# Two sums of squares of a middle phase: added elementwise ahead of one product each, instead of eight products each

## What was changed

In the back phase of the last layer ScalarE makes the squares of final_g * x for each tile behind the ones of x, GpSimd adds those of tiles 0 to 6 in between its subtractions, and VectorE adds the last. In the middle phase `sum_x` is one product over that sum, and ScalarE's squares at its start and in job 1 are gone. GpSimd adds the 8 tiles of squares of the memory in its turns 3, 4 and 5, and `sum_mem` is one product.

```diff
--- before.py
+++ after.py
@@ -1358,6 +1358,7 @@
         self.un, self.x_sq = at(106, "un", 4, S), at(106, "x_sq", 2, S)
         self.conv, self.taps = at(88, "conv", 4, S), at(132, "taps", FT, 8)
         self.next_sq = at(106, "next_sq", 2, S)
+        self.gain_sq, self.gain_sum = at(110, "gain_sq", 2, S), T.gain_sum
 
 
 def back_phase(nc, T, f, q, stale, layer, R, y_ret, y_sg, B, Q, late, gain):
@@ -1447,8 +1449,19 @@
                 beneath(last)
                 low(2 * i + 3)
                 beneath(end)
+            def add_gain_square(m):
+
+                pool.wait_ge(f["gain_squared"], m + 1)
+                if m > 1:
+                    pool.wait_ge(f["gain_added"], m - 1)
+                nc.gpsimd.tensor_tensor(B.gain_sum, B.gain_sq[:, 0, :] if m == 1 else B.gain_sum, B.gain_sq[:, m % 2, :],
+                                        ALU.add).then_inc(f["gain_added"], 1)
+
             for n in range(OUTS + 2, BACK_JOBS):
                 low(n)
+                m, part = divmod(n - DOWNS, 3)
+                if final and m >= 2 and part == 1:
+                    add_gain_square(m - 1)
             for t in range(2):
                 pool.wait_ge(f["done"], BACK_JOBS - 1 + t)
                 next_low(nc, T, pool, t)
@@ -1691,6 +1704,14 @@
                     act.wait_ge(f["x_summed"], 2)
                 square = B.next_sq if n > m else B.x_sq
                 nc.scalar.activation(square[:, m % 2, :], xT[:, m, :], ACT.Square).then_inc(f["x_squared"], 1)
+
+            def square_gain(m):
+
+                if m >= 2:
+                    act.wait_ge(f["gain_added"], max(1, m - 2))
+                nc.scalar.activation(B.gain_sq[:, m % 2, :], xT[:, m, :], ACT.Square,
+                                     scale=T.g2[:, GCOLS["final_g"][0] + m:GCOLS["final_g"][0] + m + 1]).then_inc(
+                                         f["gain_squared"], 1)
 
             def high_u(m):
 
@@ -1763,6 +1784,8 @@
                 nc.scalar.activation(h_hi[:, m, :], xT[:, m, :], ACT.Identity, scale=T.ng[:, m:m + 1]).then_inc(
                     f["z_hi"], 1)
                 square_x(m, KD + m)
+                if final:
+                    square_gain(m)
 
         @block.vector
         def _(dve):
@@ -1911,6 +1934,10 @@
                                                op1=ALU.subtract).then_inc(f["z_lo"], 1)
                 if 1 <= m <= KD - 2:
                     add_square(m, KD + m)
+            if final:
+                dve.wait_ge(f["gain_squared"], KD)
+                dve.wait_ge(f["gain_added"], KD - 2)
+                nc.vector.tensor_tensor(B.gain_sum, B.gain_sum, B.gain_sq[:, (KD - 1) % 2, :], ALU.add)
 
 
 def swap_halves(sync, out, x, sem):
@@ -2098,9 +2126,9 @@
 TAPS_FIRST, TAPS_STEPS = 6, 15
 BAND = 3 * P + S
 MID_SEMS = ("w_full*2 w_hi w_lo done took*2 tables_loaded band_loaded conv_loaded mem_loaded clock "
-            "x_squared x_summed first_rooted both_summed both_rooted r_ready x_scaled "
+            "x_summed first_rooted both_summed both_rooted r_ready x_scaled "
             "angles tables scaled_tables swapped*2 half_rotated cos_done rotated r_turned r_taken "
-            "mem_hi mem_lo mem_squared mem_summed mem_rooted mem_turned mem_taken "
+            "mem_hi mem_lo mem_squared mem_sq_added mem_summed mem_rooted mem_turned mem_taken "
             "scored masked maxed exped normed_act inverted normed swung swung_act swung_dve summed "
             "a_kept a_squared a_added a_total a_rooted a_hi a_lo early_lo "
             "gate_scaled gate_sig tapped conv_done conv_summed centred var_summed conv_rooted conv_scaled conv_silu "
@@ -2314,10 +2342,21 @@
                 nc.gpsimd.tensor_tensor(B.a_sum[:, :], B.a_sum[:, :], B.sq[:, :], ALU.add).then_inc(f["a_added"], 1)
                 pool.wait_ge(f["a_added"], g)
 
+            def add_mem_square(k):
+
+                pool.wait_ge(f["mem_squared"], k + 1)
+                if k > 1:
+                    pool.wait_ge(f["mem_sq_added"], k - 1)
+                nc.gpsimd.tensor_tensor(B.mem_sq[:, 0, :], B.mem_sq[:, 0, :], B.mem_sq[:, k, :], ALU.add).then_inc(
+                    f["mem_sq_added"], 1)
+
             pool.sem_inc(f["w_lo"], 2)
             for n in range(MID_JOBS):
                 if 2 <= n + 1 < MID_JOBS:
                     low(n + 1)
+                if n in (3, 4, 5):
+                    for k in range(*((1, 4), (4, 6), (6, KD))[n - 3]):
+                        add_mem_square(k)
                 if n - 1 in TURNED:
                     times_cos(n - 1)
                 if summed_pair(n):
@@ -2419,11 +2458,10 @@
                 columns(n, T.ps[t][:, :], hi, lo, range(2, KD), True, True)
                 columns(n, T.ps[2 + t][:, :], hi, lo, range(2), True, True).then_inc(f["done"], 1)
 
-            def sum_x(k):
-
-                pe.wait_ge(f["x_squared"], k + 1)
-                nc.tensor.matmul(T.ps[3][:, :], T.ones[:, :], B.x_sq[:, k % 4, :], start=(k == 0),
-                                 stop=(k == KD - 1)).then_inc(f["x_summed"], 1)
+            def sum_x():
+
+                nc.tensor.matmul(T.ps[3][:, :], T.ones[:, :], T.gain_sum[:, :], start=True, stop=True).then_inc(
+                    f["x_summed"], 1)
 
             def turn_r():
 
@@ -2435,11 +2473,9 @@
 
             def sum_mem():
 
-                for k in range(KD):
-                    pe.wait_ge(f["mem_squared"], k + 1)
-                    mm = nc.tensor.matmul(T.ps[4][:, 0:MEM_LEN], T.ones[:, :], B.mem_sq[:, k, :], start=(k == 0),
-                                          stop=(k == KD - 1))
-                mm.then_inc(f["mem_summed"], 1)
+                pe.wait_ge(f["mem_sq_added"], KD - 1)
+                nc.tensor.matmul(T.ps[4][:, 0:MEM_LEN], T.ones[:, :], B.mem_sq[:, 0, :], start=True,
+                                 stop=True).then_inc(f["mem_summed"], 1)
 
             def turn_mem():
 
@@ -2597,8 +2633,7 @@
             def between(n):
 
                 if n == 1:
-                    for k in range(KD):
-                        sum_x(k)
+                    sum_x()
                 if n == 5:
                     turn_r()
                 if n == 6:
@@ -2782,13 +2817,6 @@
                 elif CROSS <= n < CROSS_OUT:
                     nc.scalar.copy(B.q[:, n - CROSS, :], bank[:, :]).then_inc(f["took"][t], 1)
 
-            def square_x(k):
-
-                if k >= 4:
-                    act.wait_ge(f["x_summed"], k - 3)
-                nc.scalar.activation(B.x_sq[:, k % 4, :], xT[:, k, :], ACT.Square, scale=gain("final_g", k)).then_inc(
-                    f["x_squared"], 1)
-
             def split_mem():
 
                 act.wait_ge(f["mem_loaded"], 16)
@@ -2879,8 +2907,6 @@
                 nc.scalar.copy(M.tile(M.h_hi, k), T.ps[2 + k % 3][:, :].rearrange("p (m c) -> p m c", m=4)).then_inc(
                     f["tile_hi"], 1)
 
-            square_x(0)
-            square_x(1)
             for n in range(MID_JOBS):
                 act.wait_ge(f["done"], n + 1)
                 frees_both = n in V_JOBS or (MEM_V <= n < OUT_2 and n % 2 == 1)
@@ -2890,8 +2916,6 @@
                 if not frees_both:
                     take(n)
                 if n == 1:
-                    for k in range(2, KD):
-                        square_x(k)
                     root("first_rooted", 0, B.r1[:, :], T.ps[6][:, :], 1.0 / D, EPS)
                     act.wait_ge(f["both_summed"], 1)
                     root("both_rooted", 0, B.r[:, :], B.r[:, :], 1.0 / D, EPS)
@@ -3012,7 +3036,7 @@
 
             def combine_roots():
 
-                dve.wait_ge(f["x_summed"], KD)
+                dve.wait_ge(f["x_summed"], 1)
                 dve.wait_ge(f["first_rooted"], 2)
                 link(nc.vector.tensor_tensor(B.r[:, :], T.ps[3][:, :], B.r1[:, :], ALU.mult))
                 nc.vector.tensor_tensor(B.r[:, :], B.r[:, :], B.r1[:, :], ALU.mult).then_inc(f["both_summed"], 1)
```

More of the change, by code:

```diff
@@ L1263 @@
              "y_hi y_lo sig_done added m_hi m_lo x_added x_squared sq_added x_summed norm_rooted "
-             "sg_gated u_hi u_lo scaled taps_loaded gate_taken val_taken conv_done silu_done made gains_made z_hi z_lo")
+             "sg_gated u_hi u_lo scaled taps_loaded gate_taken val_taken conv_done silu_done made gains_made z_hi z_lo gain_squared gain_added")
 BACK_ORDER = (1, 2, 0)
@@ L1369, in back_phase @@
     nxt = T.sems["next"]
+    final = layer == DEPTH - 1
     y_rw = R.y
@@ L1970, in resident_parts @@
     T.ng2 = over(nc, next_home(nc) + 133 * 1024, "next_gains", 2 * KD)
+    T.gain_sum = over(nc, next_home(nc) + 98 * 1024, "gain_sum", S)
     T.next_hi_home = next_home(nc) + 114 * 1024
@@ L2136, in __init__ @@
         self.pos, self.ang = at(40, "pos", S, dt=mybir.dt.int32), at(42, "ang", S)
-        self.turns, self.x_sq, self.inv = at(44, "turns", S), at(46, "x_sq", 4, S), at(54, "inv", 2)
+        self.turns, self.inv = at(44, "turns", S), at(54, "inv", 2)
```

## The program it belongs to

```python
def rmsnorm(x, g):
    return x * lax.rsqrt(jnp.mean(x * x, axis=-1, keepdims=True) + EPS) * g

x = first_block(...)                  # ends in: return rmsnorm(x, final_g)
# second block
h = rms_norm(x, mix_norm_g)           # x is already normed and scaled by final_g
u = h @ w_in                          # conv gate, q, k, v
...
m = rms_norm(mem, mem_norm_g)         # mem: 256 rows of width 1024
k, v = m @ w_k, m @ w_v
```

## Baseline

| | |
|---|---|
| median of 3 runs | 2836.72 us |
| span of the profiled execution | 2839.8 us |
| PE busy | 2777.4 us (98%) |
| DVE / ACT / POOL busy | 51% / 39% / 38% |
| granted TensorE clock, each of 8 windows from 1789 to 1930 us | 1.00 |
| PE busy, 1866 to 1880 us | 13.48 of 14.00 us |
| PE busy, 1880 to 1895 us | 15.00 of 15.00 us |
| PE busy, 1895 to 1912 us | 16.74 of 17.00 us |
| one VectorE add of 128x512 (L1827) | 688 ns mean |

### Its profile

One profiled execution on the slowest core, in us unless ns is written; L12 is line 12 of the kernel. 1 busy time (PEld: TensorE's weight loads), 2 busy tenths in 40 slices (PEclk: granted clock), 3 DMA queues, 4 the chain that ended last, 5 costly groups with the idle time before them and its releaser, 6 DMA issues. The chain is left out here.

```text
span 2839.8 us, 45477 instructions
## 1 busy us (share of the span) xinstructions
PE 2777.4 (98%) x18996; PEld 2064.6 (73%) x18997; DVE 1445.8 (51%) x1776; ACT 1099.1 (39%) x1613; POOL 1080.0 (38%) x627
## 2 busy tenths in 40 slices
PE   8999999999999999999999999999999989999997
PEld 6777777888888877777888888877778764445543
DVE  6267434578862526743457785269855232222223
ACT  4484324343332448433434333255575331111112
POOL 4365433444444436543444444434444221211110
PEclk9999999999999999999999999999999999999999
DMA  5222122222222422212222232232222149999995
GB/s 178 75 86 72 48 106 89 83 92 102 94 107 96 164 71 86 72 48 106 89 87 100 89 104 96 97 107 84 88 79 104 48 189 387 419 414 413 411 411 235
DMA packets 63070, 413.83 MB, mean 146 GB/s; under 512 B 9504, under 2 KB 10272, under 8 KB 25632
## 3 DMA queue, kind: packets, MB, share of 16 engines
q1 hardware_dynamic: 62880, 411.11, 38.4%
HBM read 401.64 MB, written 4.19 MB: 143 GB/s over the span
## 5 line engine op out<-in xcount | busy, mean ns | idle before, releaser
L1437 POOL TENSOR_TENSOR w_lo<-w,next_hi 128x1024 fp32r<-128x1024 f32 (+1 forms) x244 | 546.3, 2243 | 644.9 <-ACT next_hi L1656 433.9
L1656 ACT CAST next_hi<-w 128x1024 fp32r<-128x1024 f32 (+1 forms) x152 | 156.0, 1026 | 268.7 <-PE bank L1468 249.3
L312 POOL TENSOR_TENSOR w_lo<-w,next_hi 128x1024 fp32r<-128x1024 f32 x64 | 162.3, 2537 | 223.5 <-ACT next_hi L510 223.5
L3506 PE MATMUL bank<-moe_w,moe_hg 128*64 128x512 f32 x1024 | 225.8, 594 | 0.0
L2291 POOL TENSOR_TENSOR mid_w_lo<-w,mid_w_hi 128x1024 fp32r<-128x1024 f32 x60 | 149.2, 2490 | 183.8 <-ACT mid_w_hi L2753 183.4
L3506 PEld LDWEIGHTS bank<-moe_w,moe_hg 128*64 128x64 f32 x1024 | 73.4, 137 | 141.1 <-issue 141.1
L1463 PE MATMUL bank<-h_hi,next_hi 128*128 128x512 f32 x688 | 171.1, 391 | 1.5 <-DVE back_made_lo L1861 1.5
L1465 PE MATMUL bank<-h_lo,next_hi 128*128 128x512 f32 x688 | 169.9, 389 | 0.0
L1468 PE MATMUL bank<-h_hi,w_lo 128*128 128x512 f32 x688 | 169.9, 389 | 0.0
L1748 ACT ACTIVATE back_conv<-back_un,back_taps 128x512 f32<-128x512 f32 x88 | 71.8, 816 | 238.8 <-DVE back_un L1845 238.8
L1309 ACT CAST next_hi<-w 128x1024 fp32r<-128x1024 f32 x96 | 80.1, 835 | 213.3 <-PE bank L1494 157.4
(11 more groups left out here) (620 smaller groups left out, 6478.4 us busy)
## 6 DMA issues: line engine op xcount, KB each, us to landing
moe_w<-in_moe_w SPq DMA_DIRECT2D x128, 1024.0 KB, 13.1
moe_w<-in_moe_w SPq DMA_DIRECT2D x32, 2048.0 KB, 12.3
w<-in_ffn_up SPq DMA_DIRECT2D x44, 1024.0 KB, 4.8
w<-in_w_merge SPq DMA_DIRECT2D x48, 768.0 KB, 4.3
w<-in_w_in SPq DMA_DIRECT2D x30, 1024.0 KB, 4.9
w<-in_w_mid SPq DMA_DIRECT2D x29, 1024.0 KB, 4.8
w<-in_ffn_down SPq DMA_DIRECT2D x16, 1408.0 KB, 5.8
w<-in_w_out SPq DMA_DIRECT2D x16, 512.0 KB, 4.4
```

Source lines behind the costliest of these rows:

```text
L312: nc.gpsimd.tensor_tensor(split(w_lo, c, t), raw(c, t), split(w_hi, c, t).bitcast(F32), ALU.subtract).then_inc(f["w_lo"], 1)
L1437: nc.gpsimd.tensor_tensor(split(B.w_lo, n), raw(n), split(B.w_hi, n).bitcast(F32), ALU.subtract).then_inc(f["w_lo"], 1)
L1656: nc.scalar.copy(split(B.w_hi, n), raw(n)).then_inc(f["w_hi"], 1)
L3506: mm = nc.tensor.matmul(bank[half_of(u), :], hg[:, k, slots_of(b, u)], w[:, u, k * 512:k * 512 + 512], start=(k == 0), stop=(k == KD - 1))
```

## A guess before measuring

TensorE, busy 98% of the span, was taken as the bound. On paper 9.4 - 0.7 = 8.7 us came off, but waits for casts and low weights left about +1 us net: 2837.5 us, range 2832.5 to 2841.0.

## Measured

About level: a run takes 0.14% more time than it did.

The changed kernel took 2842.52 us (median of 18 runs, 2839.54 to 2845.34) against 2838.64 us for the kernel before in the same series: a ratio of 1.0014, with a 95% interval of 1.0008 to 1.0020. It is slower by about 4 us. The 2836.72 us shown ahead came from the first three runs alone. One run of the kernel before, at 6938.8 us, was disturbed and is left out of the ratio.

The account below looks back on a forecast made before the run.

Parts of the forecast that it names:

- VectorE's path behind the memory's sum: Middle phase, after the memory's sum: the forecast gave no term for VectorE here; its net was about +1 us.
- Held casts: Middle phase, job 4: ScalarE's weight cast stays at 1886.68 us, held by VectorE's root work; TensorE waits some 4 us.
- The first saving: Sum over final_g * x: two records instead of sixteen start job 2 some 6.3 us earlier; only 1.8 survive.
- The two sums' savings: Middle phase, 14 of 16 matmul records out of each sum: 6.3 us from the first, 3.1 from the second.
- The fall of the clock: Middle phase: new waits might lower TensorE's granted clock from 1.00; one route to 2843 us, slower end given 0.11.
- The low weights of job 5: Middle phase: three GpSimd adds of about 0.8 us delay the subtraction to 1898.5–1901.3 us; TensorE waits 4 us.
- The boundary: Before the middle phase: the last VectorE add costs 0.69 us, where every engine waits.

## Afterwards

### Why the prediction was wrong

The prediction was 2837.5 us with a range of 2832.5 to 2841.0, and 0.77 on a change within 0.2%. Measured were 2842.52 us, 0.14% above the kernel before, whose median in the same series was 2838.64. The change is within 0.2%, but on the slower side of noise, and the time lies above the range. Of the 5.0 us between forecast and result, 1.9 are the kernel before itself, whose first three runs had given 2836.72. The other 3.1 are the change: the forecast had 0.8 us for it, and it cost 3.9.

**The main cause.** The memory's adds on GpSimd make the kernel slower. That part alone took 2842.65 us against 2838.30 (ratio 1.0012, 1.0003 to 1.0021), while the sum over final_g * x alone took 2839.98 (1.0006, 0.9997 to 1.0015), which cannot be told from no change. The two intervals overlap, so how the 4 us divide between the parts is not shown. The matmul records are really saved (6.81 and 3.02 us in the changed kernel's trace), but the casts, the low parts and the operands that TensorE needs next come from ScalarE, GpSimd and VectorE, which the change does not make faster and, for the memory's adds, makes slower. Seven adds on GpSimd replaced seven products of 0.43 us each. With the adds in place and all eight products kept, in a kernel without the other half of the change, the trace up to the first transposition of scores was 5.5 us longer than before; one product in place of the eight took 3.4 of them off.

**The step that failed: VectorE's path behind the memory's sum.** The forecast took TensorE as the engine that sets the time throughout, stopped at the end of the memory's sum, and put VectorE at nothing. Up to the end of job 7 its sum is nearly right: counted from the last sum of the back phase, the changed kernel's trace is 1.28 us behind there, against the forecast's 0.8. At the first transposition of scores it is 4.07 us behind. The 2.79 us in between are what the forecast had not: TensorE waited 3.01 us for VectorE there, and 0.96 before. VectorE was busy for 16.7 of 17 us from 1895 to 1912 already before the change. Beside GpSimd, which now works almost without a pause until 1916.8 us, two of its multiplications took 4.59 us and not 1.41, and one addition behind them 2.77 and not 0.69. It came to the first scores 4.8 us later, counted from the last sum of the back phase, and without waiting for TensorE. The times in this table but for the last column are counted from that sum, one trace each. TensorE turns r, the roots, by small products behind job 5; in brackets stands the idle time of VectorE ahead of the scores:

| kernel | TensorE turns r | VectorE starts on the scores | first transposition | measured |
|---|---|---|---|---|
| before | 38.85 | 63.45 (0.93) | 78.35 | 2838.64 |
| changed | 43.12 | 68.27 (0) | 82.42 | 2842.52 |
| changed, the memory's adds one turn later | 40.09 | 68.43 (0) | 81.86 | 2842.24 |
| the memory's part alone | 43.91 | 65.44 (0) | 80.53 | 2842.65 |
| the same, GpSimd writing instead of adding | 41.94 | 64.26 (1.00) | 79.45 | 2841.72 |
| the sum over final_g * x alone | 39.96 | 64.07 (1.00) | 80.51 | 2839.98 |
| the same, the cast for job 4 ahead of the second root | 39.05 | 63.34 (0.16) | 78.47 | 2841.18 |

The second and third rows show that VectorE set the pace in the changed kernel: TensorE was 3.0 us earlier at the turning of r, and the first transposition came 0.6 us earlier. That GpSimd's reading stretches VectorE's operations, and not its being busy, shows in the run where it wrote as long instead of adding: two VectorE multiplications beside it took 1.41 us and not 3.96. The Trainium skill states it in "SBUF — State Buffer", section "Who interferes with whom": a VectorE instruction with two inputs in SBUF contends with a GpSimd instruction that reads SBUF, and not with one that only writes. The traces agree, by the same 3.96 and 1.41 us. What this hold is worth in the total stays open: that run's ratio, 1.0008 (0.9999 to 1.0017), does not part from 1.0012.

**Held casts: right.** The first saving was said to vanish because ScalarE casts the weights of job 4 only behind the second root, and that root waits for VectorE, busy with the rotary tables. So it was: the cast stood at 1886.61 us, as before, and TensorE waited 5.46 us. Where the prediction had job 4 starting right behind the cast, at 1887.7, it started at 1888.17, since ScalarE's copy out of its bank stands behind the cast in the queue. With the cast and that copy moved ahead, the wait turned up one job later, 4.55 us long, and the time stayed at a ratio of 1.0006. The two sums' savings were sized well: 6.81 us where 6.3 were forecast, as the two records that are left took 0.45 us and not 0.9, and 3.02 where 3.1 were.

**The fall of the clock: left out of the sum, and hidden in the changed kernel.** The prediction named it only as the way to 2843 us. TensorE stood idle for 5.46 us, and its granted clock, 1.00 from 1866 to 1880 us, was 0.50 from 1888 to 1892 us: 1.2 and not 2.4 GHz. Job 4 took 8.09 us and not 5.44. The Trainium skill says in "TensorE: Matmul & The Clock Gate", section "What's actually happening", that a clock gate sets TensorE's clock by how busy it has been, at 1.2 or 2.4 GHz; the trace agrees, by the passes of eight products of 1.98 us that take 3.78 us behind the wait. The 2.65 us did not add to the result, though, for job 5 then had to wait for its low weights in any case, and in the trace these hang on ScalarE's squares (1895.12 us, 1895.20 before) and GpSimd's adds, not on job 4.

**The low weights of job 5: right.** The forecast had three adds of 0.8 us and 4 us of waiting. The adds took 1.07 us each (3.22 for three), and the subtraction ran from 1899.09 to 1901.90, where 1898.5 to 1901.3 were forecast. The wait was only 1.91 us because TensorE came to that pass at 1900.0 and not at 1897.2 (1896.8 by the forecast's own start of job 4, a slip that its sum does not use). Without the slow passes it would have come 2.65 us earlier and waited 4.6, an estimate: the error in the clock and the error in this wait cancel. So it is in part luck that the forecast's sum is so near up to job 7. With the adds one turn later this wait is gone and the time is about the same (1.0010), so it is not what sets the time.

**The boundary: right.** The last VectorE add was said to cost 0.7 us at the start of the middle phase; the gap grew by 0.59 us. Beneath the down projection, which was taken as free, there is one wait of 0.44 us, where GpSimd's add of the new squares drew VectorE's add of the old ones from 0.68 out to 1.78 us:

```profile
1844.82 1.76 POOL L1457 TENSOR_TENSOR gain_sum<-gain_sum,back_gain_sq 128x512 f32<-128x512 f32 x1
1845.35 1.78 DVE L1860 TENSOR_TENSOR back_sq_sum<-back_sq_sum,back_next_sq 128x512 f32<-128x512 f32 x1
...
1847.18 1.12 PE L1629 MATMUL bank<-back_sq_sum,ones 128*128 128x512 f32 x2 [0.44 <-DVE back_sq_sum L1860]
```

What single traces do not give is the total. The last two columns of the table do not run together: 80.53 us and 80.51 stand beside 2842.65 and 2839.98. From the last sum of the back phase to the summing of the convolution near 2044 us the changed kernel took 3.69 us longer, close to the 4 us measured; by 2125 us only 2.06 of them are left in the trace, since behind 2050 us both kernels have a wait of 3.5 us and the clock from 2040 to 2070 us happened to be 0.89 in the trace of before and 0.94 in that of after. That the 4 us measured are those of VectorE's path is thus likely and not shown.

### What to carry to other kernels

Before products are taken from a TensorE that seems bound, find for each following job when the casts, the low parts and the free bank would be there, in the order in which the other engines' queues hold them; where they are not earlier, the saving becomes a wait. Then look for a second engine that is busy without a pause in the same stretch (here VectorE, 16.7 of 17 us): beside it a busy share of 98% for TensorE proves little, and TensorE's waits and slow passes count only if they outlast that engine's path. A wait of some microseconds can bring slower passes behind it (here 5.5 us of waiting brought 2.7 us more), and the next wait can swallow them again, as it did here. Work moved to GpSimd is priced twice, by its place in GpSimd's queue and by what its reads do to VectorE's operations with two inputs, and the sum is followed on until the next wait for VectorE.

### What the runs showed of the hardware that was not expected

GpSimd operations that read SBUF stretched VectorE's operations with two SBUF inputs beside them, by a factor of 3 to 4 in the worst rows (two multiplications of 128x512: 1.41 us before, 4.59 beside a row of GpSimd operations; one addition of 128x512: 0.69 and 2.77). Memsets of the same length left the multiplications beside them at 1.41 us. In that same run two VectorE operations with one tensor input were stretched too, from 1.00 to 4.05 us, beside GpSimd multiplications and subtractions.

GpSimd needed 1.07 us for an add of 128x256 and 2.8 us for a subtraction of four times that size beside it, so small adds cost well over their share.

Behind waits of 4.55 to 5.59 us the same pass took between 3.40 and 3.78 us at first, against 1.98, and the following pass 2.00 to 2.84. The same wait of 5.46 us cost 2.65 us more in the changed kernel and 1.71 with the sum over final_g * x alone. For shorter waits the length alone did not tell: behind 3.31 us, with the memory's part alone, the next pass took 3.58 us; behind 3.64 us, with the adds and all eight products, it took 2.11.
